# Differential attention inside a hybrid layer: query rotations placed behind the score units, two reciprocal roots placed some slots later, projection banks copied one at a time, and gate sigmoids taken from SBUF

## The chip, the cores and the metric

The kernel runs on one core of a Trainium2 chip (trn2). The metric is the device time of one launch in microseconds (us), the median over runs; lower is better. Engines: PE is TensorE, DVE is VectorE, ACT is ScalarE, POOL is GpSimd, SP is SyncE, which issues most of the DMAs.

## The reference

One inference step of a one-layer encoder trunk, in fp32: 512 prompt rows and 8 samples of 16 rows each (640 rows, five tiles of 128). A normed and modulated input goes through one projection; a retention branch and a differential-attention branch are each projected back, merged by sigmoid gates and projected out; a mixture of 16 experts follows. The change lies in the differential-attention branch and the merge:

```
dq = rope(rms_norm(dq, qnorm_g), pos)            # 16 heads of 64
dk = rope(rms_norm(dk, knorm_g), pos)
s  = q @ k.T * 64**-0.5, block-causal mask       # two maps per value head
a  = softmax(s[map 0]) - lam * softmax(s[map 1])
o  = rms_norm(a @ v, subln_g) * (1 - lam_init)   # samples: 256 cached rows + own 16
merged = sigmoid(gate_ret) * (ret_o @ w_br_ret) + sigmoid(gate_diff) * (diff_o @ w_br_diff)
x = x + gt1 * (merged @ w_out)
```

## The kernel before, in words

`phase_r` does the input norm and the retention branch, `phase_d` differential attention, merge, output projection and experts. A matrix product is done as three fp32r matmuls of 128x512 (`mm3`, L91): high parts, and two cross terms with low parts. ACT makes the high part of each weight piece (`split_hi`), DVE (or POOL) the low part (`low_part`).

`phase_d` is written as **slots**. Its nine groups of 40 slots are `K0, V0, Q1, K1, V1, GD0, GD1, BR0, BR1` (`DIFF_GROUPS`, L1152): projections to key, value and query rows of head half 0 or 1, the two halves of the branch gate, and the two halves of the branch projection. Slot `s` of a group is one `step`: chunk k = s // 5 of the contraction for row tile t = s % 5, added into PSUM bank `pj[t]`. So bank t is complete after slots 35 + t of its group, and the first slots of the next group, which write the same banks, need them copied out (`pj_free`). A slot's half number m is half of its place in the group (only even slots have one; `place`, L1160).

Between the steps PE does the attention of each half in the fixed slots of class `Attention` (L1164). Half 0 has 16 units (four row tiles by four heads) from slot 84, one each 4 slots; half 1 16 units from slot 194, one each 3 slots. A unit u goes: PE scores into two banks; DVE maxima (`maximum`, L2397); ACT exponentials (`exps`, L2171); two slots later DVE combines the maps (`combine`, L2402); at +6 PE transposes the result (`turn`, L2683); ACT copies it out (`take_A`); at +8 PE multiplies by the values (`values`), and DVE takes the result out (`take_o`, L2412). `turn` of unit u+1 writes the PSUM bank `B[2]` that `take_o` of unit u-1 or u frees. The samples' cached keys and values run as a stream from slots 152 and 246.

Every engine runs its own list in order. ACT's and DVE's lists are loops over the slots (L2224, L2477), so an instruction's place is the slot it is written under. Three pieces of those lists matter here:

- `head_root` (L2378) and `rotate` (L2381), DVE: the reciprocal root and the five rotations (one per row tile) of a group's query or key rows. They stand at m = 6 and m = 7, 9, 11, 13, 15 of the group that follows the projection. For the second query rows that is group `K1`, slots 120 to 159, in which units 9 to 15 of half 0 run.
- `o_variance` (L2449), DVE: 12 small instructions for the output norm; that of half 0 stands four slots after its last `s_values`, at slot 197.
- the copies of finished banks, ACT: five in a row at slot 0 of the next group (`take_rows`, `take`), ahead of that slot's other work. The copy of `GD1` is a sigmoid read from PSUM; the gate of `GD0` is copied plainly and its sigmoid follows at m = 6 to 10 of `BR0` from SBUF.

```
2226:                 if m == 0:
2238:                     elif name == "GD1":
2239:                         take("GD0", lambda t: sg[:, t, 0:W], ACT.Copy)
2240:                     elif name == "BR0":
2241:                         take("GD1", lambda t: sg[:, t, W:], ACT.Sigmoid)
```

Of the kernel before, what the change touches and what calls it, by code (L numbers as in the profile page):

```python
# [29 lines left out]
ACT = mybir.ActivationFunctionType  # L30
# [5 lines left out]
DEC_B = 8  # L36
# [4 lines left out]
NT = (SEQ + DEC_B * DEC_L) // P  # L41
# [11 lines left out]
W = 512  # L53
# [1098 lines left out]
DIFF_GROUPS = ("K0", "V0", "Q1", "K1", "V1", "GD0", "GD1", "BR0", "BR1")  # L1152
RING_GROUPS = DIFF_GROUPS + ("WO0",)
STEPS = KT * NT
# [652 lines left out]
def phase_d(nc, io, K):  # L1807
# [8 lines left out]
    with ExitStack() as ctx:  # L1816
# [10 lines left out]
        v1 = sb("d_v1", [P, NT, W], F32, at=K.phase_base + NT * W * 4)  # L1827
        at = sb.at
        qT0, kT0 = (sb(f"d_{n}T0", [P, HH, NT * P], F32) for n in "qk")
        sg = sb("d_sg", [P, NT, D_MODEL], F32, at=at)  # L1830
# [4 lines left out]
        v0 = sb("d_v0", [P, NT, W], F32)  # L1835
        o1 = sb("d_o1", [P, NT, W], F32, at=at)
        at = sb.at
        rows = [sb(f"d_{n}_rows", [P, NT, W], F32) for n in "qk"]
# [62 lines left out]
        pj = K.pj  # L1901
# [54 lines left out]
        def bank_done(eng, name, t):  # L1956
            eng.wait_ge(pj_done, group(name) * NT + t + 1)

        def bank_taken(eng, name, t):
            eng.wait_ge(pj_free[t], (group(name) if name != "Q0" else -1) + 2)  # L1960
# [176 lines left out]
        def _(act):  # L2137
# [1 line left out]
                act.wait_ge(loaded[p], 16 * (group(name) + (p == 3)))  # L2139
                act.activation(hi[:, p], raw[:, p], ACT.Copy).then_inc(hi_done, 1)  # L2140

            def take_rows(i, a):
                if i and a:
                    act.wait_ge(krow_out, 32)
                for t in range(NT):
                    if (i, a) != (0, 0):
                        bank_done(act, "QK"[a] + str(i), t)
                    act.activation(rows[a][:, t], pj[t][:], ACT.Copy).then_inc(pj_free[t], 1)  # L2148

            def square_rows(i, a, t):  # L2150
                job = norm_index(i, a) * NT + t
# [4 lines left out]
                    act.wait_ge(roped, job - t)  # L2156
                act.activation(tmp[:, t % 2], rows[a][:, t], ACT.Square).then_inc(squared, 1)

            def take(name, dst, func):
                for t in range(NT):  # L2160
                    bank_done(act, name, t)
                    act.activation(dst(t), pj[t][:], func).then_inc(pj_free[t], 1)

            def take_T(i, a, t):
                job_done(act, "T", i, a, t)
# [54 lines left out]
                    act.activation(oT[i][0][:, :, SEQ:].rearrange("p h (j c) -> p h j c", c=32),  # L2220
                                   src.rearrange("p (j h c) -> p h j c", h=HH, c=32), ACT.Copy).then_inc(oT_hi_done, 1)

            take_rows(0, 0)
            for s in range(STEPS * len(DIFF_GROUPS)):  # L2224
                name, m = place(s)
                if m == 0:
                    if name == "V0":
                        take_rows(0, 1)
                    elif name == "Q1":
                        take("V0", lambda t: v0[:, t], ACT.Copy)  # L2230
                    elif name == "K1":
                        take_rows(1, 0)
                    elif name == "V1":
                        take_rows(1, 1)
                    elif name == "GD0":
                        act.wait_ge(spilled, 16)
                        take("V1", lambda t: v1[:, t], ACT.Copy)
                    elif name == "GD1":
                        take("GD0", lambda t: sg[:, t, 0:W], ACT.Copy)
                    elif name == "BR0":  # L2240
                        take("GD1", lambda t: sg[:, t, W:], ACT.Sigmoid)
                if name == "BR0" and 6 <= m < 6 + NT:
                    bank_taken(act, "GD0", m - 6)
                    act.activation(sg[:, m - 6, 0:W], sg[:, m - 6, 0:W], ACT.Sigmoid).then_inc(gate_done, 1)
                if m == 2:
                    split_hi(name, 3)
                if s == 13:
                    act.wait_ge(lam_sum, 1)
                    act.activation(lam[:, 2:4], lam[:, 0:2], ACT.Exp).then_inc(lam_exp, 1)
                elif m in (7, 12, 17) and (name != "BR1" or m < 17):  # L2250
                    split_hi(RING_GROUPS[group(name) + 1], (m - 7) // 5)
                if (name, m) in (("BR0", 17), ("BR1", 4), ("BR1", 9), ("BR1", 14)):
                    p = 0 if name == "BR0" else m // 5 + 1
                    act.wait_ge(o_loaded[p], 16)
                    act.activation(o_hi[:, p], o_raw[:, p], ACT.Copy).then_inc(o_hi_done, 1)
                for half in halves:
                    i = half.i
                    for a in range(2):
                        if some(half.rows_squared(s, a)):
                            square_rows(i, a, half.rows_squared(s, a))  # L2260
                        if some(half.rows_turned(s, a)):
                            take_T(i, a, half.rows_turned(s, a))
                    if some(half.turned(s)):
                        take_A(i, half.turned(s))
                    if some(half.scored(s)):
                        for a in (1, 0):
                            exps(i, half.scored(s), a)
                    if some(half.valued(s - 3)):
                        n = half.valued(s - 3)
                        square_o(i, n, o[i][:, n // HH, n % HH * P:(n % HH + 1) * P])  # L2270
                    if some(half.s_valued(s - 2)):
                        j = half.s_valued(s - 2)
                        square_o(i, U + j, o[i][:, NP_T, j * P:(j + 1) * P])
                    if some(half.keys_turned(s)):
                        take_keys(i, half.keys_turned(s))
                    if some(half.out_turned(s)):
                        take_O(i, half.out_turned(s))
                    if some(half.s_scored(s - 2)):
                        s_exp(i, half.s_scored(s - 2))
# [54 lines left out]
        def _(dve):  # L2334
# [142 lines left out]
            for s in range(STEPS * len(DIFF_GROUPS)):  # L2477
                name, m = place(s)
                norm = {"K0": (0, 0), "V0": (0, 1), "K1": (1, 0), "V1": (1, 1)}.get(name)
                for half in halves:  # L2480
                    i = half.i
                    if some(half.scored(s)):
# [15 lines left out]
                    if some(b):  # L2498
# [2 lines left out]
                            o_variance(i, slice(0, U))  # L2501
                        elif i and 3 <= b < 3 + NP_T:
                            o_norm(i, b - 3)
                    if half.s_valued(s - 4) == DEC_B // 2 - 1:
                        o_variance(i, slice(U if i else 0, U + 4))
                        if i:
                            o_norm(i, NP_T)
                    if i == 0 and s in O_NORM:
                        o_norm(0, O_NORM.index(s))
                if norm:  # L2510
                    if 1 <= m <= NT:
                        head_squares(*norm, m - 1)
                    if m == NT + 1:
                        head_root(*norm)
                    elif m == 2 and name == "K0":
                        lambda_sums()
                    elif m == 16 and name == "K0":
                        lambdas()
                    elif 7 <= m <= 15 and m % 2:
                        rotate(*norm, (m - 7) // 2)  # L2520
                if m == 3:
                    low_part(name, 3)
                elif m in (8, 13, 18) and name != "BR1":
# [9 lines left out]
                        dve.tensor_tensor(acc[:, t, 0:W], acc[:, t, 0:W], sg[:, t, 0:W], ALU.add).then_inc(fin, 1)  # L2533
            def merge(t):
                bank_done(dve, "BR1", t)
                bank_taken(dve, "GD1", t)
                dve.tensor_tensor(sg[:, t, W:], pj[t][:], sg[:, t, W:], ALU.mult).then_inc(pj_free[t], 1)
                bank_taken(dve, "BR1", t)
                dve.tensor_tensor(acc[:, t, W:], acc[:, t, W:], sg[:, t, W:], ALU.add).then_inc(fin, 1)
# [479 lines left out]
```

## Time and profile before

| | |
|---|---|
| time, median of 3 runs | 1539.61 us (1538.69 to 1540.84) |
| the profiled execution, its own time | 1540.82 us |
| its span, first to last instruction | 1539.0 us |
| mean granted TensorE clock over the span | 0.996 |
| PE busy | 1500.1 us (97%) |
| DVE / ACT / POOL busy | 817.4 / 649.4 / 295.8 us |

The page's chain of waits shows which work ended last at each moment; on it PE has by far the largest share (44% by engine, the three matmul lines of `mm3` 11% each), and DMA and DVE have 3% each. Slots of `phase_d` run from 735.5 us to about 1123 us of the span; slot 120 is at 837 us, slot 160 at 893 us, slot 200 at 952 us, slot 240 at 1005 us, slot 280 at 1068 us. In a view of the timeline a row is: start, duration, engine, line, operation, output<-inputs, shapes, and in brackets the idle time of the engine before it and what ended it.

### The profile page before, as it was taken

The page shows a single profiled execution, that of the slowest core. Times are in us where ns is not written, and L with a number is a line of the kernel's source. Part 1 is how long each engine was busy: PE and PEld are TensorE (multiplying, and loading weights), DVE is VectorE, ACT ScalarE, POOL GpSimd, SP SyncE. Part 2 cuts the span into 40 slices and gives each one's busy share as a digit, 9 for nine tenths or more (in the row PEclk, how much of TensorE's full clock was granted, in tenths as well). Part 3 has the DMA queues.
Part 4 walks back from the last instruction along what each step waited for, and adds up shares of the span by engine and source line. Part 5 has one row for each costly group of instructions (what it writes and reads, how often), then busy time and mean ns, then how long its engine had stood idle before and what let it go on. Part 6 is the DMA issues. An engine that isn't in the chain of part 4 may idle for free.

```text
span 1539.0 us, 21817 instructions
## 1 busy us (share of the span) xinstructions
PE 1500.1 (97%) x7974; PEld 1138.3 (74%) x7974; DVE 817.4 (53%) x1440; ACT 649.4 (42%) x1073; POOL 295.8 (19%) x177
## 2 busy tenths in 40 slices
PE   8999999999999999999999899999999999999998
PEld 6775777577757775778787676766778988887885
DVE  4332441244124312321676867745356699998998
ACT  5323211331133113312445454544323288887883
POOL 2342134223422242233100000000131100001004
PEclk9999999999999999999999999999999999999999
DMA  9555455545544654432441254134761599999996
GB/s 346 180 146 167 161 182 144 169 161 192 140 161 162 203 140 152 151 96 83 170 135 44 72 169 158 42 124 151 249 197 55 180 354 403 401 390 383 402 395 236
DMA packets 150222, 301.90 MB, mean 196 GB/s; under 512 B 16555, under 2 KB 44379, under 8 KB 149989
## 3 DMA queue, kind: packets, MB, share of 16 engines
q1 hardware_dynamic: 146310, 290.01, 55.4%
q0 software_dynamic: 3808, 10.49, 1.9%
q8 instruction: 66, 1.08, 0.3%
q14 instruction: 38, 0.31, 0.1%
HBM read 257.84 MB, written 45.77 MB: 197 GB/s over the span
## 4 chain that ended last, share of the span: by engine, by line
PE 44%; DMA 3%; DVE 3%; issue 1%; ACT 1%; POOL 0%; DVEq 0%; ACTq 0%; SPq 0%; POOLq 0%
PE pj L93 11%; PE pj L95 11%; PE pj L94 11%; DMA m_raw<-w 2%; PE d_B L2679 1%; PE d_B L2698 1%; PE d_B L2706 1%; PE d_B L2740 1%; DMA d_kc<-cache_diff_k 1%; PE d_B L2688 1%; PE d_B L2667 1%; PE d_B L2846 1%; PE d_B L2717 1%; PE d_B L1717 0%; DMA ring_raw<-w_out 0%
## 5 line engine op out<-in xcount | busy, mean ns | idle before, releaser
L93 PE MATMUL pj<-ring_hi,hT_hi 128*128 128x512 f32 x880 | 369.4, 420 | 5.2 <-ACT d_q_rows L2148 2.4
L95 PE MATMUL pj<-ring_hi,hT_lo 128*128 128x512 f32 x880 | 346.0, 393 | 0.0
L94 PE MATMUL pj<-ring_lo,hT_hi 128*128 128x512 f32 x880 | 345.3, 392 | 0.0
L511 POOL TENSOR_TENSOR ring_lo<-ring_raw,ring_hi 128x1024 fp32r<-128x1024 f32 x79 | 190.3, 2411 | 499.4 <-ACT ring_hi L585 499.3
L585 ACT ACTIVATE ring_hi<-ring_raw 128x1024 fp32r<-128x1024 f32 x79 | 83.3, 1057 | 366.3 <-DMA ring_raw<-w_in 354.4
L1577 DVE TENSOR_TENSOR m_lo<-m_raw,m_hi 128x1024 fp32r<-128x1024 f32 x188 | 222.1, 1222 | 18.0 <-ACT m_hi L1483 16.7
L93 PEld LDWEIGHTS pj<-ring_hi,hT_hi 128*128 128x128 f32 x880 | 166.8, 189 | 48.8 <-issue 15.0
L1483 ACT ACTIVATE m_hi<-m_raw 128x1024 fp32r<-128x1024 f32 x188 | 192.5, 1058 | 22.2 <-DMA m_raw<-w 19.3
L95 PEld LDWEIGHTS pj<-ring_hi,hT_lo 128*128 128x128 f32 x880 | 165.9, 189 | 36.9
L94 PEld LDWEIGHTS pj<-ring_lo,hT_hi 128*128 128x128 f32 x880 | 167.0, 190 | 28.5 <-issue 1.0
L782 DVE SCALAR_TENSOR_TENSOR r_S<-r_S,g,r_sm 128x512 f32<-128x512 f32 x64 | 45.0, 745 | 136.2 <-PE r_sm L1031 136.2
L93 PE MATMUL pj<-m_hi,m_xT_hi 128*128 128x512 f32 x248 | 98.1, 396 | 0.2 <-DVE m_lo L1577 0.2
L95 PE MATMUL pj<-m_hi,m_xT_lo 128*128 128x512 f32 x248 | 96.9, 391 | 0.0
L94 PE MATMUL pj<-m_lo,m_xT_hi 128*128 128x512 f32 x248 | 96.6, 389 | 0.0
L2140 ACT ACTIVATE ring_hi<-ring_raw 128x1024 fp32r<-128x1024 f32 x37 | 39.1, 1058 | 69.4 <-DMA ring_raw<-w_in 28.2
L93 PE MATMUL pj<-ring_hi,r_oT_hi 128*128 128x512 f32 x160 | 64.3, 402 | 0.0
L1447 POOL DMA_INDIRECT m_xe<-xg,m_si x16 | 19.5, 1217 | 228.0 <-PE d_B L1709 203.8
L94 PE MATMUL pj<-ring_lo,r_oT_hi 128*128 128x512 f32 x160 | 62.6, 391 | 0.0
L95 PE MATMUL pj<-ring_hi,r_oT_lo 128*128 128x512 f32 x160 | 62.3, 389 | 0.0
L95 PEld LDWEIGHTS pj<-m_hi,m_xT_lo 128*128 128x128 f32 x248 | 46.5, 188 | 9.9
L93 PEld LDWEIGHTS pj<-m_hi,m_xT_hi 128*128 128x128 f32 x248 | 46.6, 188 | 9.7 <-DVE m_lo L1577 0.6
L94 PEld LDWEIGHTS pj<-m_lo,m_xT_hi 128*128 128x128 f32 x248 | 46.6, 188 | 9.2
(386 smaller groups left out, 2406.3 us busy)
## 6 DMA issues: line engine op xcount, KB each, us to landing
m_raw<-w SPq DMA_DIRECT2D x188, 512.0 KB, 10.1
ring_raw<-w_in SPq DMA_DIRECT2D x72, 512.0 KB, 3.7
r_S<-state_ret SPq DMA_DIRECT2D x64, 256.0 KB, 4.6
r_ada_raw<-w_ada SPq DMA_DIRECT2D x16, 1024.0 KB, 7.0
o_state_s<-r_S SPq DMA_DIRECT2D x64, 256.0 KB, 4.3
a_raw<-w_ada SPq DMA_DIRECT2D x8, 1024.0 KB, 12.6
ring_raw<-w_in SPq DMA_DIRECT2D x32, 256.0 KB, 3.4
ring_raw<-w_br_ret SPq DMA_DIRECT2D x16, 512.0 KB, 4.1
```

The costliest lines, as they stand in the source:

```text
L93: pe.matmul(out, s_hi, m_hi, start=start, stop=False)
L94: pe.matmul(out, s_hi, m_lo, start=False, stop=False)
L95: return pe.matmul(out, s_lo, m_hi, start=False, stop=stop)
L511: pool.tensor_tensor(lo[:, p], raw[:, p], hi[:, p].bitcast(F32), ALU.subtract).then_inc(lo_done, 1)
L585: act.activation(hi[:, p], raw[:, p], ACT.Copy).then_inc(hi_done, 1)
L782: dve.scalar_tensor_tensor(S[:, u % 8], S[:, u % 8], K.g16[:, h:h + 1], job_bank("U", h, u)[:], ALU.mult, ALU.add) \
L1447: pool.indirect_dma_start(out=self.xe[e % 2][:], out_offset=None, in_=self.io["xg"][0:NT * P, :], in_offset=bass.IndirectOffsetOnAxis(ap=s ...
L1483: act.activation(self.hi[self.slot(n)][:], self.raw[self.slot(n)][:], ACT.Copy).then_inc(self.hi_done, 1)
L1577: dve.tensor_tensor(self.lo[s][:], self.raw[s][:], self.hi[s][:].bitcast(F32), ALU.subtract).then_inc(self.lo_done, 1)
L2140: act.activation(hi[:, p], raw[:, p], ACT.Copy).then_inc(hi_done, 1)
L2667: last = pe.transpose(out[:, h * P:(h + 1) * P], rows[a][:, t, h * P:(h + 1) * P], K.ident[:])
L2679: pe.matmul(out[m][:, 0:nk], qT[i][part[m], h, t * P:(t + 1) * P], kT[i][part[m], h, 0:nk], start=True, stop=False)
```

## The change

It edits ACT's and DVE's lists only; PE, POOL and SP get the same instructions in the same order. (1) Bank copies: tile t of a finished group is copied at slot 36 + t instead of all five at slot 40, so each stands one slot behind the step that completes its bank. (2) `GD1` is copied plainly; at m = 6 to 10 of `BR0` one sigmoid of 1024 columns per tile takes both gate halves from SBUF, and `merge` waits on it. (3) For group `K1` the root stands at m = 7 and the rotations at m = 9, 13, 14, 16, 18. (4) `o_variance` of half 0 stands at slot 201 instead of 197.

```
-            def take_rows(i, a):
-                if i and a:
+            def take_rows(i, a, t):
+                if i and a and t == 0:
                     act.wait_ge(krow_out, 32)
-                for t in range(NT):
-                    if (i, a) != (0, 0):
-                        bank_done(act, "QK"[a] + str(i), t)
-                    act.activation(rows[a][:, t], pj[t][:], ACT.Copy).then_inc(pj_free[t], 1)
+                if (i, a) != (0, 0):
+                    bank_done(act, "QK"[a] + str(i), t)
+                act.activation(rows[a][:, t], pj[t][:], ACT.Copy).then_inc(pj_free[t], 1)
...
+            def take_tile(name, t):
+                if name == "K0":
+                    take_rows(0, 1, t)
...
+                elif name == "GD0":
+                    take("GD0", t, sg[:, :, 0:W])
+                elif name == "GD1":
+                    take("GD1", t, sg[:, :, W:])
...
-                if m == 0:
-                    if name == "V0":
-                        take_rows(0, 1)
...
-                    elif name == "BR0":
-                        take("GD1", lambda t: sg[:, t, W:], ACT.Sigmoid)
+                t = (s + NT - 1) % STEPS
+                if s >= STEPS - NT + 1 and t < NT:
+                    take_tile(DIFF_GROUPS[(s + NT - 1) // STEPS - 1], t)
                 if name == "BR0" and 6 <= m < 6 + NT:
                     bank_taken(act, "GD0", m - 6)
-                    act.activation(sg[:, m - 6, 0:W], sg[:, m - 6, 0:W], ACT.Sigmoid).then_inc(gate_done, 1)
+                    bank_taken(act, "GD1", m - 6)
+                    act.activation(sg[:, m - 6], sg[:, m - 6], ACT.Sigmoid).then_inc(gate_done, 1)
...
+                turns = (9, 13, 14, 16, 18) if name == "K1" else (7, 9, 11, 13, 15)
...
-                    if half.s_valued(s - 4) == DEC_B // 2 - 1:
+                    if half.s_valued(s - (4 if i else 8)) == DEC_B // 2 - 1:
                         o_variance(i, slice(U if i else 0, U + 4))
...
-                    if m == NT + 1:
+                    if m == (NT + 2 if name == "K1" else NT + 1):
                         head_root(*norm)
...
-                    elif 7 <= m <= 15 and m % 2:
-                        rotate(*norm, (m - 7) // 2)
+                    elif m in turns:
+                        rotate(*norm, turns.index(m))
...
             def merge(t):
                 bank_done(dve, "BR1", t)
-                bank_taken(dve, "GD1", t)
+                dve.wait_ge(gate_done, t + 1)
```

**DVE, units 12 and 13 of half 0 (slots 134 to 138).** Before (L139 ends the root, L2405 to L2410 are `combine`, L2390 to L2395 one rotation, L2399 the maxima, L2418 `take_o`, L2474 a weight's low part):

```order
L139 SCALAR_TENSOR_TENSOR d_st<-d_st 128x40
L2405 RECIPROCAL d_sm<-d_sm 128x1
L2407 SCALAR_TENSOR_TENSOR d_sm<-d_sm,d_lam 128x1
L2408 SCALAR_TENSOR_TENSOR d_E<-d_E,d_sm 128x512
L2410 RECIPROCAL d_sm<-d_sm 128x1
L2390 TENSOR_TENSOR d_tmp<-d_q_rows,d_tabs 128x512 x2
L2393 TENSOR_TENSOR d_q_rows<-d_tmp 128x8x32
L2394 TENSOR_TENSOR d_q_rows<-d_tmp 128x8x32
L2395 TENSOR_TENSOR d_q_rows<-d_q_rows,d_st 128x512
L2399 TENSOR_REDUCE d_sm<-d_B 128x1 x2
L2418 TENSOR_SCALAR d_o_5967<-d_B,d_sm 128x128
L2474 TENSOR_TENSOR ring_lo<-ring_raw,ring_hi 128x1024
```

Of the change, the same stretch from the root's last instruction (lines are five higher from here on: L2404 the maxima, L2423 `take_o`, L2410 to L2415 `combine`, L2395 to L2400 a rotation):

```order
L139 SCALAR_TENSOR_TENSOR d_st<-d_st 128x40
L2404 TENSOR_REDUCE d_sm<-d_B 128x1 x2
L2423 TENSOR_SCALAR d_o_5967<-d_B,d_sm 128x128
L2479 TENSOR_TENSOR ring_lo<-ring_raw,ring_hi 128x1024
L2410 RECIPROCAL d_sm<-d_sm 128x1
L2412 SCALAR_TENSOR_TENSOR d_sm<-d_sm,d_lam 128x1
L2413 SCALAR_TENSOR_TENSOR d_E<-d_vc,d_sm,d_E 128x512
L2415 RECIPROCAL d_sm<-d_sm 128x1
L2395 TENSOR_TENSOR d_tmp<-d_q_rows,d_tabs 128x512 x2
L2398 TENSOR_TENSOR d_q_rows<-d_tmp 128x8x32
L2399 TENSOR_TENSOR d_q_rows<-d_tmp 128x8x32
L2400 TENSOR_TENSOR d_q_rows<-d_q_rows,d_st 128x512
```

The combine of unit 12 now stands ahead of the root, and no rotation stands between it and the maxima of unit 13 and `take_o` of unit 11; the first rotation follows unit 13's combine. One rotation stands ahead of unit 14's maxima as before, none ahead of unit 15's, and the second to fifth follow unit 15's combine.

**DVE, units 0 to 2 of half 1 (slots 197 to 202).** Before, the end of the block `o_variance` (L137, L139 are its last two) and what follows:

```order
L137 TENSOR_TENSOR d_so<-d_so 128x20
L139 SCALAR_TENSOR_TENSOR d_so<-d_so 128x20
L2399 TENSOR_REDUCE d_sm<-d_B 128x1 x2
L2405 RECIPROCAL d_sm<-d_sm 128x1
L2407 SCALAR_TENSOR_TENSOR d_sm<-d_sm,d_lam 128x1
L2408 SCALAR_TENSOR_TENSOR d_E<-d_vc,d_sm,d_E 128x128
L2410 RECIPROCAL d_sm<-d_sm 128x1
L2399 TENSOR_REDUCE d_sm<-d_B 128x1 x2
L2418 TENSOR_SCALAR d_o_5977<-d_B,d_sm 128x128
```

Of the change, with the first three of the block's twelve instructions at the end:

```order
L2479 TENSOR_TENSOR ring_lo<-ring_raw,ring_hi 128x1024
L2404 TENSOR_REDUCE d_sm<-d_B 128x1 x2
L2410 RECIPROCAL d_sm<-d_sm 128x1
L2412 SCALAR_TENSOR_TENSOR d_sm<-d_sm,d_lam 128x1
L2413 SCALAR_TENSOR_TENSOR d_E<-d_vc,d_sm,d_E 128x128
L2415 RECIPROCAL d_sm<-d_sm 128x1
L2404 TENSOR_REDUCE d_sm<-d_B 128x1 x2
L2456 TENSOR_SCALAR d_so<-d_so 128x20
L130 TENSOR_SCALAR d_so<-d_so 128x20
L132 TENSOR_SCALAR d_so<-d_so 128x20
```

The block stood ahead of unit 1's maxima; it now stands behind unit 2's maxima and ahead of unit 0's `take_o` (L2423, next after the block).

**ACT, end of `GD0` (slots 236 to 240).** Before (L2186 is `take_A`, L2178 `exps`, L2193 a square, L2162 the bank copies):

```order
L2186 ACTIVATE d_AT<-d_B 128x512
L2178 ACTIVATE d_E,d_sm<-d_B,d_sm 128x512 x2
L2193 ACTIVATE d_junk,d_so<-d_o_5977 128x128
L2186 ACTIVATE d_AT<-d_B 128x512
L2178 ACTIVATE d_vc,d_sm<-d_B,d_sm 128x512
L2178 ACTIVATE d_E,d_sm<-d_B,d_sm 128x512
L2162 ACTIVATE d_sg<-pj 128x512 x5
L2193 ACTIVATE d_junk,d_so<-d_o_5977 128x128
```

Of the change (L2202, L2194, L2209 and L2160 are the same four):

```order
L2160 ACTIVATE d_sg<-pj 128x512
L2202 ACTIVATE d_AT<-d_B 128x512
L2194 ACTIVATE d_E,d_sm<-d_B,d_sm 128x512 x2
L2160 ACTIVATE d_sg<-pj 128x512 x2
L2209 ACTIVATE d_junk,d_so<-d_o_5977 128x128
L2160 ACTIVATE d_sg<-pj 128x512
L2202 ACTIVATE d_AT<-d_B 128x512
L2194 ACTIVATE d_vc,d_sm<-d_B,d_sm 128x512
L2194 ACTIVATE d_E,d_sm<-d_B,d_sm 128x512
L2160 ACTIVATE d_sg<-pj 128x512
L2209 ACTIVATE d_junk,d_so<-d_o_5977 128x128
```

Four of the five copies now stand ahead of the last unit's exponentials. The other six group ends are alike; at the end of `GD1` four copies stand ahead of the last sample's exponential, and the table load for the sigmoid moves from there to the first sigmoid in `BR0`.

## Rows read from the trace of the kernel before

**Rows 1.** The page: busy time by engine; DMA busy tenths in 40 slices.

```profile
PE 1500.1 (97%) x7974; PEld 1138.3 (74%) x7974; DVE 817.4 (53%) x1440; ACT 649.4 (42%) x1073; POOL 295.8 (19%) x177
DMA  9555455545544654432441254134761599999996
```

**Rows 2.** Waits of PE, then of ACT, 730 to 1130 us: total us, times, longest.

```profile
PE d_B L2688 <- DVE d_o L2418: 5.6, 4, 2.6
PE d_B L2667 <- ACT d_vc L2178: 2.1, 1, 2.1
PE pj L93 <- ACT d_sg L2162: 1.9, 1, 1.9
...
ACT d_AT L2186 <- PE d_B L2688: 36.1, 26, 5.0
```

**Rows 3.** Windows: us, PE, PEld, DVE, ACT, POOL busy, granted clock, DMA share, GB/s.

```profile
858.10:860.80 2.70, 0.07 (x1) 0.01 (x1) 2.67 (x7) 0.94 (x3) 0.00 (x0) 1.00 0.00 0
948.31:951.72 3.41, 3.29 (x10) 2.57 (x10) 0.81 (x4) 2.49 (x7) 0.00 (x0) 0.50 0.00 0
952.45:955.47 3.02, 3.02 (x19) 2.22 (x20) 1.55 (x7) 1.14 (x6) 0.00 (x0) 1.00 0.78 185
1006.34:1009.75 3.41, 3.41 (x14) 2.92 (x13) 1.47 (x5) 1.18 (x4) 0.00 (x0) 0.50 0.06 4
```

**Rows 4.** Timeline of DVE, ACT and PE, slots 132 to 138.

```profile
852.68 0.18 DVE L130 TENSOR_SCALAR d_st<-d_st 128x40 int32<-128x40 int32 x1
...
855.23 0.16 DVE L2405 RECIPROCAL d_sm<-d_sm 128x1 f32<-128x1 f32 x1
...
856.42 1.27 DVE L2390 TENSOR_TENSOR d_tmp<-d_q_rows,d_tabs 128x512 f32<-128x512 f32 x2
...
859.14 1.28 DVE L2399 TENSOR_REDUCE d_sm<-d_B 128x1 f32<-128x512 f32 x2
860.34 0.34 DVE L2418 TENSOR_SCALAR d_o<-d_B,d_sm 128x128 f32<-128x128 f32 x1
...
853.20 0.20 ACT L2178 ACTIVATION_READ_ACCUMULATOR d_E<-d_B,d_sm 128x1 f32 x1
...
860.83 0.63 PE L2688 MATMUL d_B<-ident,d_E 128*128 128x128 f32 x4 [2.65 <-DVE d_o L2418]
```

**Rows 5.** Timeline of DVE, ACT and PE, slots 197 and 198.

```profile
944.96 0.17 DVE L2451 TENSOR_SCALAR d_so<-d_so 128x20 f32<-128x20 f32 x1
...
947.51 0.49 DVE L2399 TENSOR_REDUCE d_sm<-d_B 128x1 f32<-128x128 f32 x2
...
947.83 0.37 ACT L2178 ACTIVATE d_vc<-d_B,d_sm 128x128 f32<-128x128 f32 x1 [3.21 <-DVE d_sm L2399]
...
948.43 1.09 PE L2667 MATMUL d_B<-ident,d_k_rows 128*128 128x128 f32 x4 [2.13 <-ACT d_vc L2178]
```

**Rows 6.** Timeline of ACT and PE, slots 239 and 240.

```profile
1002.90 0.68 ACT L2178 ACTIVATE d_vc<-d_B,d_sm 128x512 f32<-128x512 f32 x1
...
1004.23 2.55 ACT L2162 ACTIVATE d_sg<-pj 128x512 f32<-128x512 f32 x5
...
1004.98 0.48 PE L93 MATMUL pj<-ring_hi,hT_hi 128*128 128x512 f32 x1 [1.91 <-ACT d_sg L2162]
```

**Rows 7.** Timeline of ACT and PE, slots 279 to 283.

```profile
1065.60 1.28 ACT L2162 ACT_TABLE_LOAD   x1
...
1067.59 0.47 PE L93 MATMUL pj<-ring_hi,d_oT_hi 128*128 128x512 f32 x1 [1.41 <-issue]
...
1070.81 0.52 PE L2727 MATMUL d_B<-ident,d_Ps 128*128 128x128 f32 x3 [0.46 <-DVE d_oT_lo L2469]
```

**Rows 8.** Timeline of ACT, slots 287 to 302.

```profile
1083.17 1.06 ACT L2140 ACTIVATE ring_hi<-ring_raw 128x1024 fp32r<-128x1024 f32 x1 [4.49 <-DMA ring_raw<-w_br_diff]
1084.14 1.66 ACT L2244 ACTIVATE d_sg<-d_sg 128x512 f32<-128x512 f32 x3
1087.56 0.60 ACT L2220 ACTIVATE d_oT_hi<-d_B 128x512 fp32r<-128x512 f32 x1 [1.77 <-PE d_B L2748]
```

More of the change, by code:

```diff
@@ L2157, in square_rows, with take @@
                 act.activation(tmp[:, t % 2], rows[a][:, t], ACT.Square).then_inc(squared, 1)
[L2159 to L2162, printed above, removed]
+            def take(name, t, dst):
+                bank_done(act, name, t)
+                act.activation(dst[:, t], pj[t][:], ACT.Copy).then_inc(pj_free[t], 1)
+            def take_tile(name, t):
+                if name == "K0":
+                    take_rows(0, 1, t)
+                elif name == "V0":
+                    take("V0", t, v0)
+                elif name == "Q1":
+                    take_rows(1, 0, t)
+                elif name == "K1":
+                    take_rows(1, 1, t)
+                elif name == "V1":
+                    if t == 0:
+                        act.wait_ge(spilled, 16)
+                    take("V1", t, v1)
+                elif name == "GD0":
+                    take("GD0", t, sg[:, :, 0:W])
+                elif name == "GD1":
+                    take("GD1", t, sg[:, :, W:])
             def take_T(i, a, t):
@@ L2221, in take_O @@
                                    src.rearrange("p (j h c) -> p h j c", h=HH, c=32), ACT.Copy).then_inc(oT_hi_done, 1)
-            take_rows(0, 0)
+            for t in range(NT):
+                take_rows(0, 0, t)
             for s in range(STEPS * len(DIFF_GROUPS)):
                 name, m = place(s)
-                if m == 0:
-                    if name == "V0":
-                        take_rows(0, 1)
[L2229 to L2239, printed above, removed]
-                    elif name == "BR0":
-                        take("GD1", lambda t: sg[:, t, W:], ACT.Sigmoid)
+                t = (s + NT - 1) % STEPS
+                if s >= STEPS - NT + 1 and t < NT:
+                    take_tile(DIFF_GROUPS[(s + NT - 1) // STEPS - 1], t)
                 if name == "BR0" and 6 <= m < 6 + NT:
                     bank_taken(act, "GD0", m - 6)
-                    act.activation(sg[:, m - 6, 0:W], sg[:, m - 6, 0:W], ACT.Sigmoid).then_inc(gate_done, 1)
+                    bank_taken(act, "GD1", m - 6)
+                    act.activation(sg[:, m - 6], sg[:, m - 6], ACT.Sigmoid).then_inc(gate_done, 1)
                 if m == 2:
```

## The prediction

> **What bounds the kernel now.** Start with the page's busy times [rows 1]: PE works for 97% of the span, DVE 53%, ACT 42%. The change gives PE nothing to do less, so it can only give back time in which PE stands still, or runs at a lower clock. The list of waits says where PE stands still in the attention stage [rows 2]: 5.6 us in four waits of the transposes for `take_o` on DVE, 2.1 us once for ACT's exponentials, 1.9 us once for the copy of a finished bank. The timeline has two more, 1.41 and 0.46 us, near slot 280 [rows 7]. Third, the windows with the granted clock [rows 3]: two stretches of 3.41 us each run at 0.50, that is 1.2 GHz instead of 2.4, and PE was busy in nearly all of both. The first begins while PE waits 2.13 us (948.43 ends that wait), the second 1.4 us behind a wait of 1.91 us [rows 5, 6]. The longest wait of all, 2.65 us, has no such stretch behind it: the clock there reads 1.00 [rows 3, 4].
>
> All these waits lie where the change edits. I name the places A (slots 134 to 150), B (197 to 203), C (239, 240) and D (279 to 283).
>
> **Place A, root and rotations.** In the old order DVE does, between one unit's `take_o` and the next: the root, 852.68 to 855.23, 2.55 us; the combine, 1.19 us to 856.42; a rotation, 2.72 us to 859.14; the maxima, 1.20 us; `take_o`, 0.34 us, to 860.68. PE starts its transposes 0.15 us later and had been ready 2.65 us before [rows 4]. In the new order the rotation is gone from this chain. But the combine now stands ahead of the root and must wait for the unit's exponentials, which end at 853.40 [rows 4]; the root used to fill that wait. So 2.72 us leave and about 853.40 - 852.68 = 0.7 come back: the first wait falls from 2.65 to about 0.6. The other three waits add up to 5.6 - 2.65 = 2.95 [rows 2]. Unit 14 still has one rotation ahead of its maxima (wait as before, I take 0.9); unit 15 has none (its wait goes); behind unit 15 there is a rotation and a weight's low part ahead of `take_o`, as before, but DVE reaches them with less in arrears (I take 0.9). That leaves 0.6 + 0.9 + 0.9 = 2.4 of 5.6 and gives **3.2 us**. Bounds: only the first wait shrinks, 2.0; all go, 5.6. I stay near the lower bound because both rotation and low part still stand ahead of the last `take_o`. The rotations moved to m = 14, 16 and 18 run where PE works on the cached keys; the first transposes that need them come at slots 158 to 186, the last rotation is issued at 156 and lasts 2.7 us, so I cost them at nothing. If that cover failed, the sample stream's scaling, queued behind the last rotation and a low part at slot 156, would be late for slot 161; three to four slots of about 1 us (three took 3.02, the third of [rows 3]) make that unlikely.
>
> **Place B, the output norm's variance.** The block runs from 944.96 to 947.51, 2.55 us, and the maxima of unit 1 wait behind it; ACT's exponentials start 0.32 later and PE's transposes 0.6 after that [rows 5]. Moved to slot 201 it lets those maxima go at once, so the 2.13 us go but for about 0.2 (the exponentials still lie in the chain). The new place is not free: unit 0's `take_o` is now queued behind the block, and PE's transposes at slot 203 need the bank that it frees. From the scores of slot 200 to those of 203 PE takes 3.02 us [rows 3]; DVE needs maxima 0.49, block 2.55 and `take_o` 0.34 in that time [rows 4, 5], 3.4 us, and hands over. I take a new wait of 0.6; it would be 0 if DVE starts early and up to 1.5 if ACT's bank copies delay the maxima. Net **1.3 us** (bounds 0.4 and 2.1).
>
> **Place C, bank copies.** PE waits at slot 240 because the first copy stands behind the last unit's exponentials, issued at 1002.90 and followed by the five copies, 2.55 us together [rows 6]. Now four copies stand ahead of them, each of a bank finished one slot before, and the fifth is needed only at slot 244: **1.9 us** back (bounds 1.2, if the four copies push `take_A` onto PE's path, and 1.9). The copies cost 0.51 us apiece whichever way; no work is added. At the other group ends PE shows no wait for copies now [rows 2], so they count as nothing; the price if that fails is a rival below.
>
> **Place D, sigmoids.** The same, plus a table load of 1.28 us between the last sample's exponential and the first copy [rows 7]. The copies go ahead of that exponential, the load goes to `BR0`: the waits of 1.41 and 0.46 us go, **1.9 us** (bounds 1.4 and 1.9). In `BR0` ACT gets the load, and five sigmoids of 1024 columns (1.06 us, taken from the 1024-column copy) instead of five of 512 [rows 8]. Load and the first two go into the 4.49 us in which ACT waits for a weight anyway; the other three take about 2.9 instead of 1.66, and 1.77 us lie free behind them until the transposed tile comes at 1087.56 [rows 8]. Hidden, with half a microsecond to spare; if not, up to 1 us is lost.
>
> **The clock.** Each stretch at 0.50 costs at most half its length, 1.7 us. PE was busy for 3.29 and 3.41 of 3.41 us [rows 3], though part of it in work that overlaps; I take 1.5 each, **3.0 us**, since both begin with or just behind waits that go (B and C). Lower bound 0, upper 3.4. The Trainium skill (TensorE: Matmul & The Clock Gate, HAM oscillation) warns only of idle gaps longer than either wait here; by it the clock would not have fallen at these two, nothing would come back, and the sum would be 8.3. The trace disagrees with it: both stretches are tied to waits of about 2 us. It agrees that position matters, since the longest wait cost no clock.
>
> **Sum.** 3.2 + 1.3 + 1.9 + 1.9 = 8.3 us of waits, and 3.0 of clock: 11.3. From the profiled execution's own 1540.82 us (span 1539.0, 1.8 around it, unchanged) that is 1529.5. The profiled execution lies 1.2 us over the median of the runs, 1539.61; less clock lost in those runs could be the reason, in which case less comes back as well. I keep **1529.5 us**. What PE gains at slot 280 should last to the end: later loads are issued behind PE's own steps and move with them.
>
> **Rivals.** (1) The clock does not come back: a remaining wait (A keeps about 0.9 twice) falls where it drops the clock, or the timed runs had lost none. For: a low clock does not follow every wait [rows 3]. Against: what remains is less than half of the waits that were followed by one. The sum is then 8.3 from the median 1539.6: 1531.3. That is also the time by the Trainium skill's rule above. Chance 0.22. (2) No change: the experts' stage, where the DMA engines are in their top tenths [rows 1], is paced by its transfers, and takes the gain as a wait. For: the last quarter of the DMA row. Against: its transfers are issued behind work that moves forward too, and PE is at 97%. 1539.6; chance 0.06. (3) Slower: the bank copies stop ACT. In the new order ACT stands at a bank's semaphore one slot behind PE five times in a row, with `take_A` and exponentials queued behind; if that puts all five copies on PE's path, each of seven group ends costs 2.55 us [rows 6], 17.9 in all, and the sum is 11.3 - 17.9: 1546. It decides from 1.6 us a group end. For: ACT takes its list strictly in order. Against: ACT mostly waits for PE (36.1 us in 26 waits at `take_A` alone, [rows 2]), so a copy fits into time that it has. Chance 0.03.
>
> **How the numbers follow.** My forecast has the remaining 0.69. The range: the bounds of A (2.0 to 5.6) and of the clock (0 to 3.4) are the widest, and not all go one way; 1526.5 to 1533.5 holds the forecast's spread and rival 1, and leaves out rivals 2 and 3 and the tails, some 0.15. A measurement of this kernel can tell about 0.2%, 3.1 us, from no change. Below 1536.5 is faster: 0.91. Within 3.1 us: 0.06. Slower: 0.03.
>
> **What would show it.** In the profile after: PE's waits for `take_o` at about 2.4 us instead of 5.6; none for bank copies at slots 240 and 280; the wait for the exponentials at slot 198 gone, a short one at slot 203 for `take_o` behind the variance block; no stretch at 0.50 near slots 198 and 240; the table load in `BR0`, with no new wait at slot 304. The forecast is wrong if DVE's backlog in A lasts, if the block at 201 stops PE for over 1.5 us, or if PE waits for copies at other group ends.

## The result and the profile after

| | before | changed |
|---|---|---|
| median with the first comparison | 1539.15 us (4 runs) | 1526.88 us (1526.21 to 1528.19, 4 runs) |
| ratio, 95% interval | | 0.9917 [0.9904, 0.9930] |
| all runs of this study | 1539.07 us (62 runs, 1534.90 to 1542.87) | 1527.77 us (15 runs, 1525.96 to 1530.74) |
| profiled execution, its span | 1540.82, 1539.0 us | 1526.21, 1524.3 us |
| mean granted clock of that execution | 0.996 | 0.998 |

Faster by over 0.2%, as forecast; the forecast of 1529.5 us was 2.6 us above the first median and 1.7 us above that of all runs. The first median lies inside the forecast's range, 0.4 us from its lower end; the ratio puts it outside: 0.9917 of 1539.15 is 1526.4, 0.1 us below that end.

The page of the changed kernel, busy time by engine:

```profile
PE 1495.9 (98%) x7974; PEld 1136.4 (75%) x7974; DVE 818.2 (54%) x1440; ACT 652.8 (43%) x1073; POOL 297.2 (19%) x177
```

PE has the same 7974 matmuls and is busy 4.2 us less [rows 1]: the same work at a higher mean clock (0.998 instead of 0.996). Its waits in the attention stage, changed kernel, 730 to 1130 us (total us, times, longest), answer to [rows 2]:

```profile
PE d_B L2694 <- DVE d_o L2423: 3.1, 4, 1.1
PE pj L93 <- ACT d_q_rows L2147: 2.1, 1, 2.1
PE d_B L2712 <- DMA d_kc<-cache_diff_k: 2.0, 4, 0.7
PE pj L93 <- DVE ring_lo L2479: 0.8, 1, 0.8
PE d_B L2685 <- ACT d_kT L2184: 0.3, 1, 0.3
...
PE d_B L2754 <- DVE d_ATs L2446: 0.2, 1, 0.2
```

The waits for `take_o` are 3.1 instead of 5.6 us, those for the exponentials (2.1) and for a bank copy (1.9) are gone. The longest left, 2.1 us, is at slot 0, where nothing was changed. It stood in the kernel before too, and the prediction's list of waits left it out:

```profile
PE pj L93 <- ACT d_q_rows L2148: 2.4, 1, 2.4
```

Timeline of the changed kernel, PE at places A and B (answers to [rows 4, 5]):

```profile
856.98 0.63 PE L2694 MATMUL d_B<-ident,d_E 128*128 128x128 f32 x4 [0.54 <-DVE d_o L2423]
...
863.46 0.63 PE L2694 MATMUL d_B<-ident,d_E 128*128 128x128 f32 x4 [0.89 <-DVE d_o L2423]
...
874.21 0.63 PE L2694 MATMUL d_B<-ident,d_E 128*128 128x128 f32 x4 [1.07 <-DVE d_o L2423]
...
948.89 0.30 PE L2694 MATMUL d_B<-ident,d_E 128*128 128x128 f32 x1 [0.63 <-DVE d_o L2423]
```

A keeps 0.54 + 0.89 + 1.07 = 2.5 us (forecast 2.4), B has the new wait of 0.63 at slot 203 (forecast 0.6). ACT in the changed kernel, slot 239 and `BR0` (answers to [rows 6 to 8]):

```profile
994.30 0.62 ACT L2160 ACTIVATE d_sg<-pj 128x512 f32<-128x512 f32 x1
995.88 0.60 ACT L2202 ACTIVATE d_AT<-d_B 128x512 f32<-128x512 f32 x1 [0.96 <-PE d_B L2694]
996.38 0.68 ACT L2194 ACTIVATE d_vc<-d_B,d_sm 128x512 f32<-128x512 f32 x1
...
1064.59 1.28 ACT L2249 ACT_TABLE_LOAD   x1
1065.88 2.01 ACT L2249 ACTIVATE d_sg<-d_sg 128x1024 f32<-128x1024 f32 x2
...
1071.16 2.94 ACT L2249 ACTIVATE d_sg<-d_sg 128x1024 f32<-128x1024 f32 x3
1074.48 0.60 ACT L2236 ACTIVATE d_oT_hi<-d_B 128x512 fp32r<-128x512 f32 x1 [0.39 <-PE d_B L2754]
```

The fourth copy stands ahead of the exponentials of slot 239 and leaves ACT 0.96 us to spare; load and sigmoids are done 0.39 us before the transposed tile comes (forecast half a microsecond).

**A ruler for the four places.** The start of a slot's first matmul can be read from any timeline. The distances between such starts repeat to 0.2 us in every kernel that has the same lists and the same clock there, so they price each part far better than the medians. Times are in us. A stretch is a time at a granted clock of 0.50, which is 1.2 GHz; each of those named here lasts 3.41 us. The last column names the places where one starts within 1.4 us of the end of the place's wait. Slot 0 is not in the table; there the two profiles of before, rotations only and the first of the three profiles of the changed kernel have one as well:

| kernel | A: 134 to 152 | B: 196 to 206 | C: 236 to 246 | D: 276 to 290 | low clock |
|---|---|---|---|---|---|
| before | 29.57 | 14.97 | 16.84 | 19.28 | B, C |
| before, again (fifth run) | 29.55 | 13.58 | 16.85 | 19.26 | A, C |
| rotations only | 26.29 | 13.57 | 16.82 | 19.28 | C |
| variance only | 29.54 | 12.01 | 15.26 | 19.28 | A |
| copies only | 29.54 | 13.44 | 13.11 | 19.28 | A |
| sigmoids only | 29.55 | 14.93 | 15.25 | 17.85 | A, B |
| changed (three profiles) | 26.28, 26.29, 26.28 | 12.12 each | 13.10, 13.11, 13.10 | 17.18 each | none |

### The profile page after: what moved, and what is told of

It reads as the page before. It is cut to its first block, busy times and chain, and to the rows that moved or that the text cites. A ratio compares the mean times of both kernels' runs of the same rounds, so it can differ in the third digit from the quotient of the medians.

```text
span 1524.3 us, 21822 instructions
## 1 busy us (share of the span) xinstructions
PE 1495.9 (98%) x7974; PEld 1136.4 (75%) x7974; DVE 818.2 (54%) x1440; ACT 652.8 (43%) x1073; POOL 297.2 (19%) x177
## 4 chain that ended last, share of the span: by engine, by line
PE 44%; DMA 3%; DVE 2%; issue 1%; ACT 1%; POOL 0%; DVEq 0%; ACTq 0%; SPq 0%; POOLq 0%
PE pj L93 11%; PE pj L95 11%; PE pj L94 11%; PE d_B L2685 1%; DMA d_kc<-cache_diff_k 1%; PE d_B L2712 1%; PE d_B L2704 1%; DMA m_raw<-w 1%; PE d_B L2746 1%; PE d_B L2694 1%; PE d_B L2852 1%; PE d_B L2673 1%; PE d_B L1717 1%; PE pj L1709 0%; PE d_B L2723 0%
```

## The experiments

**One part at a time.** Rotations: the root at m = 7 and the table of turns, nothing else.

```
+                turns = (9, 13, 14, 16, 18) if name == "K1" else (7, 9, 11, 13, 15)
...
-                    if m == NT + 1:
+                    if m == (NT + 2 if name == "K1" else NT + 1):
...
-                    elif 7 <= m <= 15 and m % 2:
-                        rotate(*norm, (m - 7) // 2)
+                    elif m in turns:
+                        rotate(*norm, turns.index(m))
```

> The kernel before with the root at m = 7 and the rotations at m = 9, 13, 14, 16, 18, nothing else. My theory: PE's waits for take_o between slots 134 and 150 fall from 5.6 us to about 2.5 and the stretch to slot 152 is 3.2 to 3.4 us shorter. But the changed kernel's slots 152 to 176 took 1.4 us longer than before, with more waits for the cached keys' DMA, so I expect the same here and a net gain near 2 us: 1537.1. The two stretches at 0.50 near slots 198 and 240 should still be there, since the waits that they go with are. Rival one, nothing is handed back at the cached keys: 1535.9. Rival two, where the clock falls hangs on when a wait falls and not on the wait: one or both stretches move or vanish with the shift of 2 to 3 us, and the time is up to 3 us lower still, 1534.

Measured: 1534.22 us, 0.9966 [0.9952, 0.9979], nearest to rival two, with place A 3.27 us shorter. The stretch near slot 240 is there, that behind the 2.05 us wait at slot 198 is not. Of the 1.4 us handed back at the cached keys little is there: slots 152 to 196 take 61.25 us, in the five profiles with the old rotations 60.8 to 61.4 (mean 61.1) and in the changed kernel 62.33, 61.52 and 60.89. So part of the 1.4 us was the scatter of those transfers. But over all eight profiles with moved rotations (the one with the copies at slot 35 + t left out, as ACT stops PE there) the mean is 61.7, with waits of PE for those keys of 0.2 to 1.7 us instead of 0.3 to 0.7. Some 0.7 us of place A's gain may be handed back there; no run separates it from the scatter.

Variance: slot 201 instead of 197 for half 0.

```
-                    if half.s_valued(s - 4) == DEC_B // 2 - 1:
+                    if half.s_valued(s - (4 if i else 8)) == DEC_B // 2 - 1:
```

> The kernel before with the output norm's variance of half 0 at slot 201 instead of 197, nothing else. My theory: the wait of 2.13 us at slot 198 goes, one of 0.6 comes at slot 203, and the stretch at 0.50 behind the first goes with it: 1.4 + 1.5 = 2.9 us, 1536.2; the stretch behind the wait at slot 240 stays. Rival, the clock does not come back (a low stretch follows the remaining waits elsewhere): 1.4 us, 1537.7.

Measured: 1536.61 us, 0.9986 [0.9977, 0.9996]. The 2.13 us wait is gone and one of 0.50 has come at slot 203, as expected. But the stretch at slot 240 is gone too, although its wait of 1.9 us is still there, and one has come behind the 2.65 us wait at slot 134. Windows of this kernel (columns as in [rows 3]), behind the waits at slots 134 and 240:

```profile
861.13:864.54 3.41, 3.41 (x10) 2.46 (x10) 3.30 (x8) 1.32 (x5) 0.00 (x0) 0.50 0.00 0
1002.48:1005.89 3.41, 3.41 (x21) 2.90 (x22) 1.46 (x5) 2.47 (x7) 0.00 (x0) 1.00 0.31 118
```

My theory of the clock fails here: a stretch does not belong to its wait.

Copies: each bank at slot 36 + t, the five sigmoid copies of `GD1` in a row as before.

```
-                if m == 0:
-                    if name == "V0":
-                        take_rows(0, 1)
...
+                t = (s + NT - 1) % STEPS
+                if s >= STEPS - NT + 1 and t < NT:
+                    take_tile(DIFF_GROUPS[(s + NT - 1) // STEPS - 1], t)
```

> The kernel before with the copies of finished banks at slots 36 + t, but the five sigmoid copies of GD1 in a row at slot 320 as before. My theory: the wait of 1.9 us at slot 240 goes and the stretch at 0.50 behind it too, 1.9 + 1.5 to 1.9 + 2.2 = 3.4 to 4.1 us, 1535.4; the waits at slots 280 to 283 and the stretch at slot 198 stay. Rival one, the clock does not come back: 1537.2. Rival two, the copies stop ACT at the other five group ends: slower than 1539, with waits of PE for banks or exponentials near slots 40, 80, 120, 160, 200.

Measured: 1534.34 us, 0.9972 [0.9957, 0.9987]. The wait at slot 240 is gone: C takes 13.11 us instead of 15.25 without a low clock, 2.1 us. No new wait of PE for banks at other group ends. The 1.41 us wait at slot 280 stays, as it should.

Sigmoids: `GD1` copied plainly, five in a row, and sigmoids of 1024 columns in `BR0`, for which `merge` waits.

```
-                        take("GD1", lambda t: sg[:, t, W:], ACT.Sigmoid)
+                        take("GD1", lambda t: sg[:, t, W:], ACT.Copy)
...
-                    act.activation(sg[:, m - 6, 0:W], sg[:, m - 6, 0:W], ACT.Sigmoid).then_inc(gate_done, 1)
+                    bank_taken(act, "GD1", m - 6)
+                    act.activation(sg[:, m - 6], sg[:, m - 6], ACT.Sigmoid).then_inc(gate_done, 1)
...
```

> The kernel before with GD1 copied plainly (five in a row at slot 280) and five sigmoids of 1024 columns in BR0, nothing else. My theory: the table load of 1.28 us leaves the path at slot 280 and is hidden in BR0: the waits of 1.41 and 0.46 us fall to about 0.3 in all, 1.5 us back, 1537.6; both stretches at 0.50 stay. Rival, the load and the longer sigmoids are late for the transposed tile in BR0: a new wait there of up to 1 us, 1538.6 or no change.

Measured: 1537.32 us, 0.9981 [0.9970, 0.9992]. D is 1.43 us shorter, the load is hidden; the other 0.67 us of D needs the copies one by one too. Windows of this kernel behind the waits at slots 134, 198 and 240:

```profile
860.94:864.35 3.41, 3.31 (x10) 2.57 (x10) 3.34 (x7) 1.47 (x5) 0.00 (x0) 0.50 0.00 0
949.69:953.10 3.41, 3.41 (x14) 2.22 (x13) 0.49 (x2) 3.31 (x11) 0.00 (x0) 0.50 0.28 48
1004.97:1008.38 3.41, 3.41 (x21) 2.91 (x22) 1.46 (x5) 2.47 (x7) 0.00 (x0) 1.00 0.30 114
```

Again another set: A and B. My expectation that both stretches of before stay is wrong.

**Whose is the low clock?** The kernel before, unchanged, in a second profile.

> The kernel before, a second profiled execution. The question is whether the stretches at 0.50 belong to fixed waits. My prediction's theory: they are again behind the waits of 2.13 us (slot 198) and 1.9 us (slot 240), and not behind the 2.65 us (slot 134). Rival, a draw in each execution: the runs of one part alone showed stretches behind the 2.65 us wait in three profiles of three and behind the other two in some, so here any of the four waits of 1.9 us or more (slots 0, 134, 198, 240) can have one, in another set than before. Time 1535 to 1543, the spread of 23 runs.

Measured: 1538.35 us. Windows behind the waits at slots 134, 198 and 240, and the waits of PE for `take_o` in the same execution:

```profile
861.65:865.06 3.41, 3.41 (x9) 1.58 (x9) 3.27 (x10) 0.59 (x3) 0.00 (x0) 0.50 0.17 26
948.48:951.89 3.41, 3.23 (x20) 2.50 (x21) 1.30 (x6) 2.95 (x9) 0.00 (x0) 1.00 0.04 7
1005.01:1008.42 3.41, 3.41 (x14) 2.96 (x13) 1.47 (x5) 1.04 (x5) 0.00 (x0) 0.50 0.01 2
```

```profile
PE d_B L2688 <- DVE d_o L2418: 4.3, 2, 2.6
```

The same program with the same waits, and another pair of them is followed by 1.2 GHz: A and C here, B and C in the first profile. So the place differs from one execution to the next, like a draw; what decides it is not shown. The stretch at A costs nothing: A took 29.55 us with it and 29.57 without. From the end of the wait to the multiplication by the values PE took 4.61 us (860.69 to 865.30) instead of 3.02 (860.83 to 863.85), so it lost 1.6 us. But the waits of 0.92 and 0.40 us that stood behind it in the first profile are gone (four waits of 5.6 us in all [rows 2], now two of 4.3): there PE's time is set by DVE. At B a stretch costs 14.95 - 13.53 = 1.4 us, at C 16.84 - 15.25 = 1.6 us.

**The changed kernel again**, twice, to see how much of the miss belongs to the change.

> The changed kernel again, in more rounds, to see how much of the 2.6 us by which it beat the forecast belongs to the change. Theory one, the start was wrong: the sum of 11.3 us holds and it should have been taken from the median of before (1539.05 in 23 runs) and not from the profiled execution's 1540.82: ratio 0.9927, 1527.8. Theory two, the sum was too small by 1 us or more, as the four parts alone (4.8 + 2.4 + 4.7 + 1.7 = 13.6) would have it: 1525.4 to 1526.9. Either way, if the low clock is a draw behind waits of about 2 us, this kernel, which has only one such wait left, should show a narrower spread than the 8 us of before: about 3 us.

> The changed kernel a third time. From slot 0 to slot 359 two profiles of it took 382.4 and 383.5 us and two of the kernel before 394.2 and 392.1: 10.2 us less, while the medians differ by 12.3 and 11.4. If the gain is what the stage shows, the ratio is 0.9934 (10.2 us); if the two medians so far are right, 0.9922 (12 us). The pieces between slots 134 and 152, 196 and 206, 236 and 246, 276 and 290 should again take 26.3, 12.1, 13.1 and 17.2 us, within 0.1.

Measured: 1527.68 us, 0.9926 [0.9913, 0.9940], and 1528.38 us, 0.9929 [0.9916, 0.9943]. Theory one's ratio, 0.9927, was met; the sum of four parts measured alone, 13.6 us, would be 0.9912, which is outside both intervals, though inside that of the first comparison. I put it down to the scatter of medians, which no run shows. The third ratio lies between its two theories; its stage took 382.9 us, so 10.2 us less than before is what the profiles find there (three against two), and the medians of all runs say 11.3. The four places took what the first profile showed, to 0.01 us. The spread of 15 runs is 4.8 us, not 3. The 8.0 us of before are those of 62 runs; the standard deviation is 1.7 us here and 1.6 there, so the expected narrower spread is not shown.

**Nearer to the bank, and farther.** The copies at slot 35 + t, then at 37 + t, in the changed kernel.

```
-                t = (s + NT - 1) % STEPS
-                if s >= STEPS - NT + 1 and t < NT:
-                    take_tile(DIFF_GROUPS[(s + NT - 1) // STEPS - 1], t)
+                t = (s + NT) % STEPS
+                if s >= STEPS - NT and t < NT:
+                    take_tile(DIFF_GROUPS[(s + NT) // STEPS - 1], t)
```

> The changed kernel with the copy of bank t at slot 35 + t, the slot of the step that completes the bank, instead of one slot behind: ACT stands at the semaphore longer, with exponentials and the copies of transposed tiles queued behind. This is the prediction's rival of a slower kernel made sharper. My theory: ACT has time, as it mostly waits for PE, so at most 0.3 us per group end is lost: no change, within 2 us. The rival: ACT's stop goes onto PE's path where units run at the group ends (slots 115 to 124, 155 to 160, 195 to 204, 235 to 244): 0.7 us or so in each of them for several copies, 4 us or more in all, and new waits of PE for exponentials or take_A there.

> The changed kernel with the copy of bank t at slot 37 + t, two slots behind the step that completes the bank, instead of one. At slot 35 + t the time was 7.5 us over the changed kernel. Theory: what costs is ACT standing at a bank that is not complete, so that from one slot behind on nothing more is won; the copies of banks 3 and 4 now fall into slots 40 and 41, still ahead of the steps of slots 43 and 44 that need them: no change, 1527.5, within 1.5 us. Rival one, one slot behind still stops ACT in part: 1 to 2 us faster. Rival two, the last copies come behind exponentials and PE waits for the banks at slots 43 and 44: 1 to 2 us slower.

Measured at 35 + t: 1535.15 us, 0.9977 [0.9967, 0.9987], 7.5 us over the changed kernel in the same comparison. So the copies stop ACT here, as the prediction's third rival had it for the slot behind. Timeline of this kernel, ACT and PE at slots 196 to 198:

```profile
945.00 0.49 PE L2685 MATMUL d_B<-d_kT,d_qT 64*128 64x128 f32 x4 [1.38 <-ACT d_kT L2184]
...
946.47 0.60 ACT L2160 ACTIVATE d_v<-pj 128x512 f32<-128x512 f32 x1 [1.72 <-PE pj L95]
946.96 0.36 ACT L2194 ACTIVATE d_vc<-d_B,d_sm 128x128 f32<-128x128 f32 x1
...
947.56 1.09 PE L2673 MATMUL d_B<-ident,d_k_rows 128*128 128x128 f32 x4 [1.13 <-ACT d_vc L2194]
```

ACT stands 1.72 us for a bank that PE has yet to complete, with the exponentials behind it; PE then waits 1.13 us for those. B takes 15.96 us instead of 12.12 (a low stretch in it), C 14.72 instead of 13.10, D 17.88 instead of 17.18. ACT's waits for banks, first of this kernel (20.3 us in 18 waits), then of the changed one (5.3 us in 5):

```profile
ACT d_sg L2160 <- PE pj L95: 7.8, 6, 2.0
ACT d_v L2160 <- PE pj L95: 5.2, 5, 2.2
ACT d_k_rows L2147 <- PE pj L95: 5.0, 5, 2.4
ACT d_q_rows L2147 <- PE pj L95: 2.3, 2, 1.3
...
ACT d_k_rows L2147 <- PE pj L95: 3.1, 2, 2.1
ACT d_sg L2160 <- PE pj L95: 1.3, 1, 1.3
ACT d_q_rows L2147 <- PE pj L95: 0.7, 1, 0.7
ACT d_v L2160 <- PE pj L95: 0.2, 1, 0.2
```

At 37 + t: 1529.29 us, 0.9937 [0.9923, 0.9950], and the places take 26.28, 12.01, 13.11 and 17.16 us, the same as the changed kernel. The median is 0.9 to 2.4 us over the three of the changed kernel, but the intervals overlap and the profile shows no wait of PE for it: no difference is shown. One slot behind is enough, and nothing that the places show is left to win.

**What A still keeps.** The rotations at m = 14, 15, 16, 18, 19, all behind the combine of unit 15; run twice.

```
-                turns = (9, 13, 14, 16, 18) if name == "K1" else (7, 9, 11, 13, 15)
+                turns = (14, 15, 16, 18, 19) if name == "K1" else (7, 9, 11, 13, 15)
```

> The changed kernel with the rotations at m = 14, 15, 16, 18, 19 instead of 9, 13, 14, 16, 18, so that all five stand behind the combine of unit 15. My theory, that each of place A's remaining waits (0.54, 0.89, 1.07 us) is a rotation or a low part ahead of take_o: the second goes, the third falls to about 0.3, the first stays (root): 1.6 us less than the changed kernel. Rival: DVE's arrears only move, to the samples' maxima and scaling behind slot 155, and PE waits there for as much: no change. Worse if the scaling of the first sample, behind the last rotations, stops PE at slots 161 to 165 by more than 1.6 us.

> The changed kernel with the rotations at m = 14, 15, 16, 18, 19 again: a second median. If the gain over the changed kernel of 1.6 us is real, 1525 to 1526.5 again; if it was chance, 1527 to 1528.

Measured: 1526.05 us, 0.9912 [0.9899, 0.9925], and 1526.66 us, 0.9924 [0.9911, 0.9938]. A takes 23.95 and 23.96 us, 2.3 us less than in the changed kernel and 5.6 us less than before, as much as stood in [rows 2]. The wait of 1.07 us, expected to fall to 0.3, is gone. The waits for `take_o`, 730 to 1130 us, of the second:

```profile
PE d_B L2694 <- DVE d_o L2423: 1.2, 2, 0.6
```

One is the 0.54 us at slot 138, the other the 0.63 us at slot 203. Over ten runs the median is 1526.26 us, 1.5 us under the changed kernel's: the best version of this study, by a margin that the profile shows and the medians only suggest.

**The variance in two pieces**, six instructions at slot 198 and six at 201, with those rotations.

```
...
-                    if half.s_valued(s - (4 if i else 8)) == DEC_B // 2 - 1:
-                        o_variance(i, slice(U if i else 0, U + 4))
-                        if i:
-                            o_norm(i, NP_T)
+                    if i and half.s_valued(s - 4) == DEC_B // 2 - 1:
+                        o_variance(i, slice(U, U + 4))
+                        o_norm(i, NP_T)
+                    if i == 0 and s in (198, 201):
+                        o_variance(0, slice(0, U + 4), (s - 198) // 3)
```

> The rotations at m = 14, 15, 16, 18, 19 and also the variance block in two pieces, six instructions at slot 198 and six at slot 201, instead of twelve at 201. Theory: the wait of 0.63 us at slot 203 comes from the block's length ahead of take_o, so half of it goes unseen and the wait goes; the half at slot 198 has the combine of unit 1 and the maxima of unit 2 behind it, due only at slot 203: 0.6 us less than with the rotations alone, below what the time can tell, so to be read from the profile. Rival: the piece at slot 198 delays the maxima of unit 2 and a wait for exponentials of up to 1 us comes at slots 201 to 203: no gain.

Measured: 1527.30 us, 0.9922 [0.9908, 0.9935]. The wait at slot 203 is gone and B takes 11.47 instead of 12.13 and 12.22 us: the 0.6 us is there at the place, and the time cannot show it.

## Where the prediction was right, and the step that failed

**Place A** was forecast at 3.2 and gave 29.55 - 26.28 = 3.27 us. The upper bound, 5.6, is what the later rotations then gave, so the rotations held nearly all of it; what the root's own move from m = 6 to 7 gave was not run apart. The moved rotations were costed at nothing for the cached keys' slots; the 0.7 us seen there is not separated from the scatter.

**Place B**: 1.3 forecast, 13.53 - 12.12 = 1.4 measured, with the new wait at slot 203 of the forecast size. **Place C**: 1.9 forecast, 15.25 - 13.10 = 2.15 measured. **Place D**: 1.9 forecast, 19.28 - 17.18 = 2.1 measured, the load hidden with 0.39 us to spare. Slots 290 to 310, where the load now stands, take 14.39 us instead of 14.40: no new wait came there. Waits in all: 8.9 instead of 8.3 us.

**The clock** was 3.0 us for a wrong reason. "Both stretches are tied to waits of about 2 us" holds in one execution only. Even there a third stretch was left out, at 736.68 behind the 2.4 us wait at slot 0; and the row of [rows 3] read for the 2.65 us wait covers the wait itself, though what follows was at 1.00 too. Which of the waits at slots 0, 134, 198 and 240 is followed by 1.2 GHz differs from execution to execution; the 2.65 us wait has one behind it in four of five profiles, at no cost. Of the five profiles that still have each wait, two have the stretch at B and three at C: 0.4 x 1.4 + 0.6 x 1.6 = 1.5 us in the mean. The runs point higher: the mean granted clock of 58 of them was 0.9962 before, that of 15 of the changed kernel 0.9987, and among the runs of before 0.001 of clock goes with 1.2 us (1539.3 at 0.996, 1538.1 at 0.997); that makes 3.0 us. In the 15 runs of the changed kernel the time does not fall with the clock (1527.9 at 0.998, 1528.1 at 0.999), so the 3.0 is the weaker of the two estimates.

**The step that failed** is the start of the sum: "From the profiled execution's own 1540.82 us". That execution lies 1.75 us over the median of 62 runs, and the forecast lies 1.73 us over the median of the changed kernel; the gain itself, 11.3 us forecast, is 1539.07 - 1527.77 = 11.3 measured. The rivals' times were taken from the median (1531.3 is 1539.6 less 8.3), the forecast alone from one execution. The other 0.9 of the 2.6 us by which the first median missed is the distance of the median of those four runs from that of all 15. I had seen the excess and reasoned that less clock lost in the other runs would give less back. That fits the draws at B and C, where less was lost in the mean than in the first profile. That the gain came out at 11.3 is therefore luck in part: the waits were 0.6 us short, and the clock, if it is all that remains of the gain (11.3 - 8.9 = 2.4), was 0.6 us too much. With the measured terms, 8.9 + 1.5 to 3.0 from the median 1539.07 gives 1527.2 to 1528.7, and the 1527.77 lies in it. Whether the clock is nearer 1.5 or 3.0 in timed runs, and whether the cached keys take back some 0.7, stays open; the profiles are too few.

**The rivals.** (1) The clock did come back: none of the three profiles of the changed kernel has a stretch at 0.50 between slots 4 and 359; one has it at slot 0, behind the wait that the change leaves alone. (2) The experts did not take the gain: from slot 359 to the end the changed kernel needs 408.05, 407.99 and 409.30 us, the kernel before 409.35 and 409.00. (3) At one slot behind ACT stands at banks for 5.3 us in five waits, and PE has no wait for a bank or for exponentials; at none behind it stands for 20.3 us, and PE waits.

The Trainium skill (TensorE: Matmul & The Clock Gate, HAM oscillation) warns there only of idle gaps longer than any wait of this stage; by it 8.3 us was the sum. The rows above disagree: stretches at 1.2 GHz follow waits of 1.9 to 2.65 us, and with the copies at slot 35 + t one follows waits of 1.38 and 1.13 us. The same page (The HAM clock gate) says that what the gate goes by does not restart with the kernel, so that one kernel sees it differently from run to run; with that the two profiles of before agree.

## What to carry to other kernels

Take the profile's one execution for the sizes of waits, and the median of the runs for the start; and see first whether what you subtract is in every execution (a wait in an engine's order) or drawn in each (a low clock behind it). Where an engine takes its list in order, place a step that waits for another engine one slot behind the event, not at it: here none behind cost 7.5 us and two behind won nothing. Moving DVE work off the chain that a transposing PE waits on paid at its place, piece by piece, because each wait had one named instruction ahead of it; whether a later wait takes part of it back (here perhaps 0.7 us at the cached keys) has to be looked for behind the place.

## What was not expected of the hardware

The low clock behind a wait is like a draw: in one program, at one place, with the wait within 0.1 us of the same length, the 3.41 us behind it ran at 0.50 or at 1.00. The length of the wait alone does not settle it. With the copies at slot 35 + t one began at 947.46 us, as a wait of 1.13 us ended and 2.5 us after one of 1.38. Ahead of this stage, near 118 us, one came behind a wait of 1.66 us (copies at 37 + t) and one behind 1.73 us (later rotations, second run), but none behind 1.74 us at the same place in the third profile of the changed kernel. None came behind the 1.62 us at slot 150 in any of the five profiles that have it. Where the waits at these places are 1.1 us or less, the three profiles of the changed kernel show none. And 1.6 us lost to the low clock at place A was worth nothing, as DVE set the pace there.
